# The output projection of the first mixer in plain fp32, and both norms behind it, in one block

## The diff under test

The two blocks of the residual and the projection, and the two norms, become one block. The output projection runs as plain fp32 matmuls, eight per tile, straight from the weight tiles and the mixer's output, without the split. The last four tiles of `w_out` go to memory of their own instead of the slots, so they are requested right behind `xl`, and the query tiles take each slot after its use. ScalarE multiplies `xl` by ALPHA, and VectorE evacuates with one operation per tile instead of two. The matmuls of the first mean are issued between the tiles, two tiles late; those of the second mean follow the shift of each piece. The loops over tiles are written out instead of being loops on the engines.

```diff
--- before.py
+++ after.py
@@ -441,13 +441,6 @@
     nc = core.nc
     with ExitStack() as ctx:
         front(core, ctx, a, vec, const)
-    mix = core.x1
-    with ExitStack() as ctx:
-        xl, pre, xc = (core.sb(ctx, name, [P, C, N]) for name in ("xl", "pre", "xc1"))
-        tmp = core.sb(ctx, "tmp", [P, U, N])
-        add_residual(core, a, "w_out", mix, xl, pre, tmp, lambda t: core.mod[:, bass.ds(t + 16, 1), 0],
-                     lambda u: a["w_query"][u], load_x=a["x"][:, :, NC:L], alpha=ALPHA)
-        norm(core, pre, N, core.x1, True, [(0, N, core.vcols("ln_gamma0"), core.vcols("ln_beta0"))], xc, pre)
 def front(core, ctx, a, vec, const):
@@ -1268,31 +1261,142 @@
                  (o_normed, 4), (o_turned, 4), (mixed, 6), (sg_made, 1)))
-def add_residual(core, a, w, moving, x, out, tmp, gate, next_tiles, load_x=None, alpha=None):
+class CentredParts:
+    def __init__(self, core, ctx_sb, name, x, out, gain, shift, banks):
+        self.core, self.x, self.out, self.gain, self.shift = core, x, out, gain, shift
+        self.mean, self.var = (b[:, 0:N] for b in banks)
+        self.xc, self.sq = ctx_sb(f"{name}_centred", [P, C, N]), ctx_sb(f"{name}_squares", [P, C, N])
+        self.std, self.rstd = (ctx_sb(f"{name}_{part}", [P, N]) for part in ("std", "rstd"))
...
+    def tensor_mean(self, pe, c):
+        ins = self.core.nc.tensor.matmul(self.mean, self.core.avg[:], self.x[:, c, :], start=(c == 0), stop=(c == C - 1))
+        if c == C - 1:
+            ins.then_inc(self.mean_ready.sem, 1)
+    def tensor_var(self, pe):
+        for c in range(C):
+            pe.wait_ge(self.squared.sem, self.squared.at(c + 1))
+            last = self.core.nc.tensor.matmul(self.var, self.core.avg[:], self.sq[:, c, :], start=(c == 0), stop=(c == C - 1))
+        last.then_inc(self.var_ready.sem, 1)
+    def vector(self, dve):
+        nc = self.core.nc
+        dve.wait_ge(self.mean_ready.sem, self.mean_ready.at(1))
+        for c in range(C):
+            nc.vector.tensor_tensor(self.xc[:, c, :], self.x[:, c, :], self.mean, ALU.subtract).then_inc(self.centred.sem, 1)
+        dve.wait_ge(self.std_ready.sem, self.std_ready.at(1))
+        nc.vector.reciprocal(self.rstd[:], self.std[:]).then_inc(self.inverted.sem, 1)
+        dve.wait_ge(self.inverted.sem, self.inverted.at(1))
+        dve.wait_ge(self.centred.sem, self.centred.at(C))
+        for c in range(C):
+            nc.vector.scalar_tensor_tensor(self.out[:, c, :], self.xc[:, c, :], self.gain[:, c:c + 1], self.rstd[:], ALU.mult, ALU.mult)\
+                .then_inc(self.scaled.sem, 1)
+    def scalar(self, act):
+        nc = self.core.nc
+        for c in range(C):
+            act.wait_ge(self.centred.sem, self.centred.at(c + 1))
+            nc.scalar.activation(self.sq[:, c, :], self.xc[:, c, :], ACT.Square).then_inc(self.squared.sem, 1)
+        act.wait_ge(self.var_ready.sem, self.var_ready.at(1))
+        nc.scalar.activation(self.std[:], self.var, ACT.Sqrt, bias=self.core.col("eps", 0)).then_inc(self.std_ready.sem, 1)
+        for c in range(C):
+            act.wait_ge(self.scaled.sem, self.scaled.at(c + 1))
+            nc.scalar.activation(self.out[:, c, :], self.out[:, c, :], ACT.Identity, bias=self.shift[:, c:c + 1]).then_inc(self.shifted.sem, 1)
...
+def mixer_output(core, a, mix, h, within):
     nc = core.nc
-    own = core.count("residual_gated")
-    base = own.base
-    if load_x is not None:
-        loaded = core.count("residual_loaded")
-        with nc.Block() as block:
-
-            @block.sync
-            def _(sp):
-                sp.dma_start(x[:], load_x).then_inc(loaded.sem, 16)
-                sp.wait_ge(loaded.sem, loaded.at(16))
-        loaded.passed(16)
-
-    def evacuate(dve, t, u):
-        nc.vector.tensor_scalar(tmp[:, u, :], core.bank[u][:, 0:N], gate(t), None, ALU.mult).then_inc(own.sem, 1)
-        dve.wait_ge(own.sem, base + t + 1)
-        return nc.vector.scalar_tensor_tensor(out[:, bass.ds(t, 1), :], x[:, bass.ds(t, 1), :],
-                                              1.0 if alpha is None else alpha,
-                                              tmp[:, u:u + 1, :], ALU.mult, ALU.add)
-
-    with ExitStack() as ctx:
-        project_split(core, Halver(core, ctx, w), lambda t: a[w][t], C, Split(core, ctx, w, moving, N), 0, N, evacuate, next_tiles)
-    own.passed(C)
+    place = [32.0]
+    def take(name, shape):
+        kb = math.prod(shape[1:]) * 4 / 1024
+        t = within(place[0], name, shape)
+        place[0] += kb
+        return t
+    xl, pre = take("xl", [P, C, N]), take("pre", [P, C, N])
+    late = [take(f"out_tile_{t}", [P, C, P]) for t in range(U, C)]
+    one = CentredParts(core, take, "norm_residual", pre, core.x1, core.vcols("ln_gamma0"), core.vcols("ln_beta0"), core.bank[4:6])
+    two = CentredParts(core, take, "norm_modulated", core.x1, h, core.mod[:, 32:40, 0], core.mod[:, 24:32, 0], core.bank[6:8])
+    loaded, late_loaded, doubled, used, added = core.count("residual_loaded"), core.count("late_out_loaded"), core.count("residual_scaled"), core.tiles_used, core.count("residual_gated")
+    tile = [core.slot[t] for t in range(U)] + late
+    with nc.Block() as block:
+        @block.sync
+        def _(sp):
+            sp.dma_start(xl[:], a["x"][:, :, NC:L]).then_inc(loaded.sem, 16)
+            for t in range(U, C):
+                sp.dma_start(tile[t][:].rearrange("p c m -> p (c m)"), a["w_out"][t]).then_inc(late_loaded.sem, 16)
+            for u in range(U):
+                sp.wait_ge(used.sem, used.at(u + 1))
+                core.load_tile(sp, u, a["w_query"][u])
+        @block.tensor
+        def _(pe):
+            def mean(t):
+                pe.wait_ge(added.sem, added.at(t + 1))
+                one.tensor_mean(pe, t)
+            for t in range(C):
+                if t < U:
+                    pe.wait_ge(core.landed[t].sem, core.landed[t].at(16))
+                else:
+                    pe.wait_ge(late_loaded.sem, late_loaded.at(16 * (C - U)))
+                    pe.wait_ge(added.sem, added.at(t - 3))
+                for c in range(C):
+                    last = nc.tensor.matmul(core.bank[t % 4][:, 0:N], tile[t][:, c, :], mix[:, c, :], start=(c == 0), stop=(c == C - 1))
+                last.then_inc(used.sem, 1)
+                if t >= 2:
+                    mean(t - 2)
+            mean(C - 2)
+            mean(C - 1)
+            one.tensor_var(pe)
+            for c in range(C):
+                pe.wait_ge(one.shifted.sem, one.shifted.at(c + 1))
+                two.tensor_mean(pe, c)
+            two.tensor_var(pe)
+        @block.scalar
+        def _(act):
+            act.wait_ge(loaded.sem, loaded.at(16))
+            for t in range(C):
+                nc.scalar.activation(xl[:, t, :], xl[:, t, :], ACT.Copy, scale=ALPHA).then_inc(doubled.sem, 1)
+            one.scalar(act)
+            two.scalar(act)
+        @block.vector
+        def _(dve):
+            for t in range(C):
+                dve.wait_ge(doubled.sem, doubled.at(t + 1))
+                dve.wait_ge(used.sem, used.at(t + 1))
+                nc.vector.scalar_tensor_tensor(pre[:, t, :], core.bank[t % 4][:, 0:N], core.mod[:, 16 + t, 0:1], xl[:, t, :], ALU.mult, ALU.add)\
+                    .then_inc(added.sem, 1)
+            dve.wait_ge(used.sem, used.at(C))
+            one.vector(dve)
+            dve.wait_ge(one.shifted.sem, one.shifted.at(C))
+            two.vector(dve)
...
 EARLY_IN_CHOICE = 28
@@ -1322,8 +1426,7 @@
             with ExitStack() as c1:
                 h = split.source = core.sb(c1, "h_whole", [P, C, N])
                 stage = core.sb(c1, "early_stage", [P, STAGES, N])
-                xc, sq = within(0, "xc2", [P, C, N]), within(8, "sq2", [P, C, N])
-                norm(core, core.x1, N, h, True, [(0, N, core.mod[:, 32:40, 0], core.mod[:, 24:32, 0])], xc, sq)
+                mixer_output(core, a, core.x1, h, within)
                 qt = within(16, "qt", [P, 16, N])
                 def to_q(dve, t, u):
```

More of the change, by code:

```diff
@@ L1268, in front, with passed @@
                  (o_normed, 4), (o_turned, 4), (mixed, 6), (sg_made, 1)))
-def add_residual(core, a, w, moving, x, out, tmp, gate, next_tiles, load_x=None, alpha=None):
-    nc = core.nc
-    own = core.count("residual_gated")
-    base = own.base
-    if load_x is not None:
-        loaded = core.count("residual_loaded")
-        with nc.Block() as block:
-            @block.sync
-            def _(sp):
-                sp.dma_start(x[:], load_x).then_inc(loaded.sem, 16)
-                sp.wait_ge(loaded.sem, loaded.at(16))
-        loaded.passed(16)
-    def evacuate(dve, t, u):
-        nc.vector.tensor_scalar(tmp[:, u, :], core.bank[u][:, 0:N], gate(t), None, ALU.mult).then_inc(own.sem, 1)
-        dve.wait_ge(own.sem, base + t + 1)
-        return nc.vector.scalar_tensor_tensor(out[:, bass.ds(t, 1), :], x[:, bass.ds(t, 1), :],
-                                              1.0 if alpha is None else alpha,
```

(24 more changed lines are left out.)

## The computation

```python
x = layer_norm(ALPHA * x + g1_l * (mix_l @ w_out[i]), ln_gamma[i, 0], ln_beta[i, 0])
...
y_l = peer(modulate(x, sh2_l, sc2_l), peer_w_query[i], peer_sub_keys[i], peer_u[i], peer_v[i])

def modulate(x, shift, scale):
    return layer_norm(x) * (1.0 + scale) + shift
```

## Baseline

| | value |
|---|---|
| median of the runs | 2849.29 us |
| profiled execution | 2850.88 us (span 2848.9 us) |
| PE busy | 2648.4 us (93%) |
| PEld busy | 2281.8 us (80%) |
| DVE busy | 1992.1 us (70%) |
| ACT busy | 1397.3 us (49%) |
| mean granted TensorE clock | 0.959 |
| PE busy from 360 to 460 us of the span | 65.98 us |

### Profiler output for the unedited kernel

How to read it: one execution, slowest core, us unless ns; L and a number is a source line. 1 busy time by engine, 2 the same in 40 slices (tenths; PEclk the granted TensorE clock), 3 DMA queues, 4 the chain that set the end, 5 groups by cost and what they waited for, 6 DMA issues and landing times. The chain is left out here.

```text
span 2848.9 us, 42679 instructions
## 1 busy us (share of the span) xinstructions
PE 2648.4 (93%) x14696; PEld 2281.8 (80%) x14696; DVE 1992.1 (70%) x2717; ACT 1397.3 (49%) x1711; POOL 0.2 (0%) x4
## 2 busy tenths in 40 slices
PE   8979868999999999999598998978999999999998
PEld 3769758888788989998487997866888888888886
DVE  6768245988777777776444653526798888888986
ACT  3444233133444444444343443324777677777775
POOL 0000000000000000000000000000000000000000
PEclk8989989999999999999799998988999999999999
DMA  6531223542678787776152553414998999998985
GB/s 243 202 110 45 67 74 120 176 121 82 226 265 289 281 304 266 270 268 197 43 178 67 183 180 116 170 60 177 354 348 333 357 345 330 363 336 330 376 326 222
DMA packets 223363, 626.87 MB, mean 220 GB/s; under 512 B 15304, under 2 KB 23592, under 8 KB 222888
## 3 DMA queue, kind: packets, MB, share of 16 engines
q1 hardware_dynamic: 223272, 625.67, 62.2%
HBM read 619.32 MB, written 6.29 MB: 220 GB/s over the span
## 5 line engine op out<-in xcount | busy, mean ns | idle before, releaser
L2959 DVE TENSOR_TENSOR wide_low<-wide,wide_high 128x2048 fp32r<-128x2048 f32 x288 | 656.9, 2286 | 125.2 <-ACT wide_high L2917 123.8
L2917 ACT ACTIVATE wide_high<-wide 128x2048 fp32r<-128x2048 f32 x288 | 551.1, 1919 | 189.5 <-DMA wide<-in_moe_gu 110.7
L224 DVE TENSOR_TENSOR expert_tile_low<-slot,expert_tile_high 128x1024 fp32r<-128x1024 f32 x216 | 263.9, 1223 | 128.6 <-ACT expert_tile_high L216 125.1
L216 ACT ACTIVATE expert_tile_high<-slot 128x1024 fp32r<-128x1024 f32 x216 | 227.3, 1054 | 190.0 <-PE bank L233 69.6
L2827 PE MATMUL bank<-wide_high,xg_high 128*128 128x512 f32 x768 | 304.0, 396 | 0.0
L2828 PE MATMUL bank<-wide_high,xg_low 128*128 128x512 f32 x768 | 299.6, 390 | 0.0
L2831 PE MATMUL bank<-wide_low,xg_high 128*128 128x512 f32 x768 | 207.3, 392 | 0.6 <-DVE wide_low L2959 0.6
L232 PE MATMUL bank<-h_high,expert_tile_high 128*128 128x256 f32 x704 | 173.3, 284 | 0.0
L233 PE MATMUL bank<-h_low,expert_tile_high 128*128 128x256 f32 x704 | 172.7, 283 | 0.0
L1761 PE MATMUL bank<-expert_tile_high,act_hi 128*128 128x512 f32 x512 | 161.3, 397 | 11.1 <-DVE act_lo L1902 11.1
L2831 PEld LDWEIGHTS bank<-wide_low,xg_high 128*128 128x128 f32 x768 | 143.0, 188 | 34.3 <-DVE wide_low L2959 4.7
(11 more groups left out here) (491 smaller groups left out, 5119.6 us busy)
## 6 DMA issues: line engine op xcount, KB each, us to landing
wide<-in_moe_gu SPq DMA_DIRECT2D x192, 1024.0 KB, 5.9
wide<-in_moe_d SPq DMA_DIRECT2D x96, 1024.0 KB, 6.8
slot<-in_peer_u SPq DMA_DIRECT2D x128, 512.0 KB, 4.3
slot<-in_peer_v SPq DMA_DIRECT2D x128, 512.0 KB, 4.4
slot<-in_w_in SPq DMA_DIRECT2D x72, 512.0 KB, 3.5
picked_or_ada<-in_ada_w SPq DMA_DIRECT2D x48, 512.0 KB, 5.1
ada_slot<-in_ada_w SPq DMA_DIRECT2D x48, 512.0 KB, 4.6
slot<-in_ffn_gu SPq DMA_DIRECT2D x48, 512.0 KB, 3.3
```

Source lines behind the costliest of these rows:

```text
L216: core.nc.scalar.activation(self.tile_hi[:, place % 2], core.slot[u][:], ACT.Copy).then_inc(self.hi_ready.sem, 1)
L224: core.nc.vector.tensor_tensor(self.tile_lo[:, place % 2], slot[:], self.tile_hi[:, place % 2].bitcast(F32), ALU.subtract)\
L2917: nc.scalar.activation(w_hi[n % NB][:].rearrange("p c n -> p (c n)"), wide[n % U][:], ACT.Copy).then_inc(hi_ready.sem, 1)
L2959: nc.vector.tensor_tensor(w_lo[n % NB][:].rearrange("p c n -> p (c n)"), wide[n % U][:], w_hi[n % NB][:].rearrange("p c n -> p (c n)").bit ...
```

## Timing with the edit

About level: a run takes 0.45% less time than it did.

The changed kernel takes 2835.68 us (median of 7 runs, 2828.95 to 2841.23); the kernel before, 2848.46 us in the 7 runs now behind it (2845.08 to 2849.41). The ratio is 0.9955, 95% interval 0.9939 to 0.9970: 12.8 us faster, by the interval 8.5 to 17.4 us. The forecast was 2838.7 us, in the range 2834 to 2843.5 us. The profiled execution took 2836.78 us, its span is 2834.5 us and its mean granted clock 0.961.

The account below looks back on a forecast made before the run. The stage was taken as a serial chain, so savings on it come off the whole time: 6.1 + 5.5 - 1.0 = 10.6 us, from 2849.3 to 2838.7 us, range 2834 to 2843.5 us.

Parts of the forecast that it names:

- The head: Start of the stage: TensorE's first matmul at about 368.0 us instead of 377.87, no longer behind xl's load and operand splitting.
- The projection and first mean: 72 plain fp32 matmuls: 32 us plus 2.3 us for half clock, first mean complete at 402.3 us, 6.1 us saved.
- The second mean: Between the two norms' centrings: its matmuls run behind the shifts, only about 0.5 us remains, 5.5 us saved.
- the clock term: Second mean's matmuls: starting at half clock, they lag the shifts by up to 2.5 us; 1 us taken off the saving.
- The late weight tiles: Projection's last tiles, 2 MB behind 1 MB of xl: have until about 385 us and should not hold it up.
- The rest of the kernel: After the second mean: the second norm's rest and the query projection stay as they are.

## Looking back

### Why the prediction was right, and which steps of it were off

The main cause is that TensorE no longer stands idle at the head of the stage. Before, its first matmul of the output projection came 10.21 us after the stage's first issue; after, 0.04 us. The larger part of that, 6.5 us, is the residual load `xl`, which had a block of its own although only the evacuation needs it. With that load alone issued inside the projection's block, and nothing else changed, the stage fell from 68.96 to 62.23 us, 6.7 of the full change's 12.9 us. The other 3.7 us of the head were the splitting of the operands, which plain fp32 does without, and are in part paid back by longer products. The second cause is the second mean, whose matmuls now run beside the shifts of the first norm: 3.1 us.

- **The head.** Forecast: first matmul at about 368.0 us on the old trace's scale, 9.9 us earlier. Measured: 10.17 us. Right. Holding TensorE in the changed kernel until xl had landed brought 6.17 us of it back.
- **The projection and first mean.** Forecast: 32 us for 72 plain matmuls, and 2.3 us for half clock at the head, 34.3 us. Measured: 31.48 us to the first centring. This is the step that failed: the clock was at 1.00, 2.4 GHz, from the first matmul, so the 2.3 us never came. I had carried over the 0.55 of the old head, but that was what 12 us of idle time had left; now only 1.82 us lie between the mixer's last work on TensorE and the projection. Holding TensorE until xl had landed put 7.99 us there, and the granted clock was 0.50 in the next 5.5 us, which cost 2.78 us beyond the wait. The rest of the miss, 0.5 us, has two parts: a plain matmul cost 0.431 us (3.45 us per eight), where I had taken 3.55 us per eight, 0.9 us less for 72; and about 0.4 us at the end, up to the centring, stood in no term of the sum.
- **The second mean.** Forecast: 5.5 us saved by running it beside the shifts, less 1.0 us for half clock, 4.5 us (its own terms, 5.86 + 0.3 - 0.5, make 5.7 us rather than 5.5). Measured: 17.00 down to 13.35 us, 3.65 us. The mechanism was right; the clock term was too small. The granted clock in the first 3 us was 0.50, the eight matmuls took 5.18 us, and they ended 2.4 us after the last shift, the lag I had called possible and priced at 1. At full clock they would take about 3.6 us, an estimate from a tile's eight, so the half clock cost some 1.6 us. With these matmuls held until all shifts were done, in the same block, the gap was 16.44 us: 3.1 us of the gain is the overlap. Of the 0.56 us left, 0.26 us is the meeting of the engines.
- **The late weight tiles.** Forecast not to hold TensorE up: right. The last was issued at 368.7 us and none took over 8.4 us to land; the first of them was used at 380.80 us, with no gap ahead of it.
- **The rest of the kernel.** Forecast to stay: right. Behind the stage lie 2412.3 us before and 2412.4 us after.

So the forecast of 10.6 us saved came out at 12.8 us: 0.3 us more from the head, 2.8 us more from the projection, 0.9 us less from the second mean, 2.3 us net in the stage. That the total came so near is in part luck: the misses have opposite signs, and seven more runs of the same changed kernel gave 10.9 us against the kernel before.

What the prediction did not say is how little plain fp32 brings. Alone, with the load's block left in place, it made head and projection 1.7 us longer and the kernel slower (2854.2 us against 2850.0 us): the splitting left the head, but eight plain matmuls take 3.45 us and the split products of a tile 2.88 us, the period of the old loop at full clock, so eight tiles cost 27.6 instead of 23.0 us. By the Trainium skill, page "FP8 and Floating Point Precision", section "TensorE Precision Notes", a true fp32 product is four passes through the array. In the traces a plain matmul takes 3.6 times an fp32r one at full clock (0.431 against 0.12 us) and four times at half clock (0.85 against 0.213 us, from their starts), so it costs more than the three fp32r products that it replaces. Put in beside the load moved into the projection's block, plain fp32 made head and projection 1.1 us longer.

That kernel, with the load moved in and plain fp32 but both norms in blocks of their own, has a stage of 62.8 us; the changed one has 56.1 us. The 6.7 us between them come with the single block and the clock, and the traces split them: 3.0 us is the norm gap, with the second mean beside the shifts; 1.8 us the half clock that this execution of the former had in its products and the latter had not; 1.5 us the idle time of TensorE between the last product and the first mean; 0.3 us the head. Of that 1.55 us, 1.2 us are the last tile's evacuation with two operations of VectorE (it ends at 394.72 us, the products at 393.50 us) and 0.3 us the meeting of the engines. In the changed kernel the means of the two tiles ahead of it run beside the last evacuation, a single operation, and TensorE does not stop. The mean's matmuls themselves cost TensorE the same 0.44 us each between the tiles as in a row behind them, and the late tiles' own memory and the written-out loops gained nothing visible: products and first mean, clock and waits taken off, agree within 0.1 us. The single block with split products was not tried.

### What to carry to other kernels

Look for a block, or a wait, whose data only the end of the next block needs, and price it by the time TensorE stands idle ahead of its first matmul: moving one 1 MB load saved 6.7 us here. Price such idle time twice, once as itself and once as the half-clock matmuls behind it (6.2 us of waiting cost 9.0 us: itself and 2.8 us of half clock). Fewer instructions and no operand splitting are not a gain on a chain that TensorE bounds: plain fp32 cost 1.1 us with the load out of the way, and 1.7 us where TensorE had stood idle for it.

### What the runs showed that was not expected

- Full clock at the start of a dense row of matmuls can be lost again. After 1.82 us of idle time the granted clock stayed at 1.00 in the three traces with that head; in the one execution with 2.17 us (the load moved in, plain fp32) it was 1.00 at first, then 0.50 for part of the next 4 us, with TensorE busy throughout, and cost 1.8 us. What decides it stays open.
- The second mean's eight matmuls, the same work each time, took 5.18, 5.21, 5.41, 5.48, 5.76, 5.86 and 6.69 us in the traces of seven kernels, mainly by where in them the clock rose: the mean granted clock over them was 0.55 in the slowest and 0.71 in the fastest two (in the changed kernel and the one with TensorE held at the head the pace of the shifts bounds them too). A microsecond of such a sum can't be forecast from one trace.
- The stage repeated within 0.01 us between two executions of the changed kernel, while the same untouched code behind it took 2412.4 and 2416.3 us. For a change of a few microseconds in a kernel of 2850, the stage of one trace tells more than the median of ten times. It is not free of chance either: the 1.8 us above and the 1.5 us between the slowest and the fastest second mean are the clock's, and only the changed kernel was traced twice.
